# A sample group's recurrence over four MLP blocks instead of two, with padded weight rows and states laid out by half heads

## The edit

The recurrence goes over the up halves of blocks 1, 2, 3 and 4, four units (two heads) in each: retention in 1 and 2, HGRN2 in 3 and 4. A unit has eight up groups instead of four. There are four state buffers instead of five, all in other places, since fewer tiles of the output projection's operand are done with by then; the head norm and gate go by two heads per block. The state inputs and outputs are laid out so that a unit has 4 KB in a row per partition (before: 512 bytes in a row). The weight inputs have a gap of 256 bytes after every 8 KB. The blocks with recurrence keep two of the eight PSUM banks out of the up half's rotation, so now four of them do. In the beginning of the MLP stage one ScalarE copy comes before a norm instead of after it.

```diff
-SAMPLE = (3, 4)
+SAMPLE = (1, 2, 3, 4)
...
-    sret = din("sret", [16, 4, 128, 128])
+    sret = din("sret", [4, 2, 128, 8, 128])
...
-    w_out = din("w_out", [128, 8, D])
-    w_up = din("w_up", [8, 128, 8, 512])
-    w_down = din("w_down", [8, 128, 4, D])
+    w_out = din("w_out", [128, 4, ROW + GAP])          # ROW = 2048, GAP = 64
+    w_up = din("w_up", [8, 128, 2, ROW + GAP])
+    w_down = din("w_down", [8, 128, 2, ROW + GAP])
...  # SyncE
-                sp.dma_start(out=S0f[u % 5], in_=src[8 * half:8 * half + 8, h, :, :].rearrange("j p v -> p j v")).then_inc(d_s0[u % 5], 16)
+                sp.dma_start(out=S0f[u % 4], in_=src[h, half]).then_inc(d_s0[u % 4], 16)
...
-                if n == 16 * SAMPLE[0] - 8:
-                    for u in range(5):
+                if n in (16, 17, 18):
+                    for u in {16: (0, 3), 17: (1,), 18: (2,)}[n]:
                         load_state(u)
-                for half in range(2):
-                    u = n - 16 * SAMPLE[half] - 7
-                    if 0 <= u < 8:
-                        if u >= 1 and 8 * half + u + 4 < 16:
-                            load_state(8 * half + u + 4)
-                        store_state(8 * half + u)
-                    if u == 8 and half == 0:
-                        load_state(12)
+                u, part = divmod(n - 16 * SAMPLE[0] - 8, 2)
+                r, s = u % 8, u // 8
+                if part == 0 and 0 <= s < 4 and r < 4:
+                    store_state(4 * s + r)
+                if part == 0 and u >= 1 and 0 <= (u - 1) // 8 < 3 and (u - 1) % 8 < 4:
+                    load_state(4 * ((u - 1) // 8) + (u - 1) % 8 + 4)
...  # GpSimd's staging
-                    g.dma_start(out=wu_s[n], in_=w_up[n]).then_inc(d_stu, 16)
+                    g.dma_start(out=wu_s[n].rearrange("p (a k) n -> p a (k n)", a=2), in_=w_up[n, :, :, 0:ROW]).then_inc(d_stu, 16)
...  # TensorE, up
-                        u = 8 * SAMPLE.index(b) + cb
+                        u = 4 * SAMPLE.index(b) + cb // 2
...
-                        sample_out(u)
+                        if cb % 2 == 0:
+                            sample_out(u)
...
-                        if b in SAMPLE and f % 2:
-                            sample_update(u, f // 2 % 2)
+                        if b in SAMPLE and f % 4 == 3:
+                            sample_update(u, f // 4 % 2)
...  # ScalarE
-                        if f % 4 == 2 and u < u0 + 7:
+                        if f % 8 == 4 and u < 4 * s + 3:
                             sample_cast(u + 1)
-                        if b == SAMPLE[0] and f % 4 == 2 and f >= 6:
+                        if s < 2 and f % 8 == 2 and f >= 8:
                             sample_decay(u - 1)
```

More of the change, by code:

```diff
@@ L21 @@
 GAM = [1.0 - 2.0 ** (-5.0 - h) for h in range(4)]
+ROW = 2048
+GAP = 64
 SBUF_BASE = 16640
@@ L96, in build_nc @@
     shp = dout("shp", [4, 128, 128])
-    srs = dout("srs", [16, 4, 128, 128])
-    shs = dout("shs", [16, 4, 128, 128])
+    srs = dout("srs", [4, 2, 128, 8, 128])
+    shs = dout("shs", [4, 2, 128, 8, 128])
     wu_s = nc.dram_tensor("wu_s", [8, 128, 8, 512], BF16, kind="Internal").ap()
@@ L133, in build_nc @@
         sqh = A("sqh", [512], BF16)
+        at_t1 = A.at
         t1r = A("t1r", [512], F32)
         t1h = A("t1h", [512], F32)
+        at_rsr = A.at
         rsr = A("rsr", [512], F32)
@@ L179, in build_nc @@
         A2 = Places(nc, at_ogT)
[L180 to L184, removed]
+        S0f = [A2(f"S0f{k}", [8, 128], F32) for k in range(3)]
+        assert A2.at <= at_ogT + 8 * 6 * 128 * 2
+        S0f.append(Places(nc, at_S)("S0f3", [8, 128], F32))
+        S0b = [Places(nc, at)(f"S0b{k}", [8, 128], BF16) for k, at in enumerate((at_rsr, at_rsr + 2048))]
+        Vexp = [Places(nc, at)(f"Vexp{k}", [8, 128], BF16) for k, at in enumerate((at_t1, at_t1 + 2048))]
         A3 = Places(nc, at_win)
@@ L286, in build_nc @@
         a_c = sem("a_c")
-        d_s0 = [sem(f"d_s0_{k}") for k in range(5)]
-        d_s1 = [sem(f"d_s1_{k}") for k in range(5)]
+        d_s0 = [sem(f"d_s0_{k}") for k in range(4)]
+        d_s1 = [sem(f"d_s1_{k}") for k in range(4)]
+        a_sqs = sem("a_sqs")
+        p_sss = sem("p_sss")
+        v_t1s = sem("v_t1s")
+        a_ls = sem("a_ls")
+        a_rs = sem("a_rs")
+        g_ogs = sem("g_ogs")
         a_s0b = sem("a_s0b")
@@ L390, in load_state @@
                 src = (sret, shg)[u // 8]
-                if u >= 5:
-                    sp.wait_ge(d_s1[u % 5], 16 * (u // 5))
-                elif u == 4:
+                if u >= 4:
+                    sp.wait_ge(d_s1[u % 4], 16 * (u // 4))
+                elif u == 3:
                     sp.wait_ge(d_st, 32)
-                elif u == 0:
-                    sp.wait_ge(p_pm, 9)
-                sp.dma_start(out=S0f[u % 5], in_=src[8 * half:8 * half + 8, h, :, :].rearrange("j p v -> p j v")).then_inc(d_s0[u % 5], 16)
+                else:
+                    sp.wait_ge(p_pm, 2 * u + 2)
+                sp.dma_start(out=S0f[u % 4], in_=src[h, half]).then_inc(d_s0[u % 4], 16)
             def store_state(u):
@@ L407, in store_state @@
                     sp.wait_ge(v_s1, u - 7)
-                sp.dma_start(out=dst[8 * half:8 * half + 8, h, :, :].rearrange("j p v -> p j v"), in_=S0f[u % 5]).then_inc(d_s1[u % 5], 16)
+                sp.dma_start(out=dst[h, half], in_=S0f[u % 4]).then_inc(d_s1[u % 4], 16)
             def uses(b, l):
@@ L485, in _ @@
             sp.wait_ge(d_st, 32)
-            for k in range(5):
-                sp.wait_ge(d_s1[k], 16 * len(range(k, 16, 5)))
+            for k in range(4):
+                sp.wait_ge(d_s1[k], 16 * 4)
             for b in (NB - 2, NB - 1):
@@ L569, in _, with normed_sample @@
                     stage(2 * i - 1)
+            def normed_sample(s):
+                h = 2 * (s % 2)
+                g.wait_ge(v_t1s, s + 1)
+                g.wait_ge(a_rs, s + 1)
+                g.tensor_tensor(out=ogT[:, NT - 1, 4 * (s // 2) + h:4 * (s // 2) + h + 2, :], in0=heads(t1r)[:, 0:2, :],
+                                in1=heads(rsr)[:, 0:2, :], op=ALU.mult).then_inc(g_ogs, 1)
             def expanded(u, k):
@@ L574, in expanded @@
                 src = vp[0] if u < 8 else vph[0]
-                if u == 0:
-                    g.wait_ge(p_pm, 12)
                 if u >= 2:
                     g.wait_ge(p_us, 2 * (u - 2) + k + 1)
+                else:
+                    g.wait_ge(g_ogr, 16)
+                    g.wait_ge(g_ogh, 16)
+                if u >= 4 and u % 4 == 0:
+                    g.wait_ge(g_ogs, u // 4)
                 g.tensor_tensor(out=Vexp[u % 2][:, 4 * k:4 * k + 4, :], in0=bc_last(rowm[:, s0:s0 + 4], 128),
@@ L586, in _ @@
                 if b in SAMPLE:
-                    u0 = 8 * SAMPLE.index(b)
+                    u0 = 4 * SAMPLE.index(b)
                     expanded(u0, 0)
@@ L600, in _ @@
                                     op=ALU.mult).then_inc(g_aT, 1)
-                    if b in SAMPLE and f < 28:
-                        expanded(u0 + f // 4 + 1, f // 2 % 2)
+                    if b in SAMPLE and f < 24 and f % 4 == 3:
+                        expanded(u0 + f // 8 + 1, f // 4 % 2)
                 if b in SAMPLE:
-                    (normed_ret if b == SAMPLE[0] else normed_hg)(NT - 1)
+                    normed_sample(SAMPLE.index(b))
         @block.tensor
@@ L770, in out_proj @@
                 if i == NT - 1:
-                    pe.wait_ge(g_ogr, NT)
-                    pe.wait_ge(g_ogh, NT)
+                    pe.wait_ge(g_ogs, 4)
                 for half in range(2):
@@ L790, in out_proj @@
                         else:
-                            pe.wait_ge(v_t1r if b - 1 == SAMPLE[0] else v_t1h, NT)
-                            pe.wait_ge(a_lr if b - 1 == SAMPLE[0] else a_lh, NT)
+                            pe.wait_ge(v_t1s, SAMPLE.index(b - 1) + 1)
+                            pe.wait_ge(a_ls, SAMPLE.index(b - 1) + 1)
                     elif half == 0:
@@ L841, in sample_update @@
                 pe.wait_ge(g_vx, 2 * u + k + 1)
-                if u % 8 or k:
+                if u % 4 or k:
                     pe.wait_ge(v_us, 2 * u + k)
@@ L845, in sample_update, with sample_sums @@
                           start=True, stop=True).then_inc(p_us, 1)
[L847 to L856, removed]
+            def sample_sums(s):
+                pe.wait_ge(v_us, 8 * s + 8)
+                pe.wait_ge(a_sqs, s + 1)
+                sq = (sqr if s < 2 else sqh)[:, 0:256]
+                mm = pe.matmul(ps[7][:, 0:256], lhsT=ones, rhs=sq, start=True, stop=s >= 2)
+                if s < 2:
+                    mm = pe.matmul(ps[7][:, 0:256], lhsT=ones[0:2, :], rhs=epsr[0:2, 1, 256 * s:256 * s + 256], start=False, stop=True)
+                mm.then_inc(p_sss, 1)
             def up_begin():
@@ L1126, in _, with gated_sample @@
                     normed(i + 2)
+            def gated_sample(s):
```

(78 more changed lines are left out.)

6 lines of the change are left out of this document (3 added, 3 removed).

## The computation

```python
# per head, o and the new state, from the state s0 (zero for the prompt, an input for the samples)
A = jnp.einsum('bhtd,bhsd->bhts', qb, kb) * decay          # (B: with a decay for each d)
o = jnp.einsum('bhts,bhsv->bhtv', A, vb) + jnp.einsum('bhtd,bhdv->bhtv', qb * jnp.exp(b), S)
S_new = S * jnp.exp(b_last)[..., None] + jnp.einsum('bhsd,bhsv->bhdv', k_dec, vb)
# after the mixer
xs = xs + (head_rmsnorm(o, w) * gate) @ w_out              # both groups of heads side by side
xs = xs + jnp.square(jax.nn.relu(rmsnorm(xs, norm_ffn_w) @ w_up)) @ w_down
# y = rmsnorm(xs, final_norm_w); the new states are outputs, too
```

## Where the time went without the edit

| what (core 1, the slowest of the profiled execution) | value |
|---|---|
| time of the profiled execution | 988.09 us |
| span of core 1 (all cores: 969.0 to 986.5) | 986.5 us |
| TensorE busy | 891.6 us, 90% |
| VectorE / ScalarE / GpSimd busy | 453.1 / 433.3 / 288.2 us |
| hardware DMA queue: packets, MB, share of 16 engines | 59540, 166.47, 51.5% |
| software DMA queue (the staging): packets, MB, share | 848, 18.88, 17.0% |
| granted TensorE clock, mean of core 1 | 0.965 |

### Its profile

One profiled execution on the slowest core, in us unless ns is written; L12 is line 12 of the kernel. 1 busy time (PEld: TensorE's weight loads), 2 busy tenths in 40 slices (PEclk: granted clock), 3 DMA queues, 4 the chain that ended last, 5 costly groups with the idle time before them and its releaser, 6 DMA issues.

```text
span 986.5 us, 20066 instructions; the slowest of 8 cores (969.0 to 986.5 us)
## 1 busy us (share of the span) xinstructions
PE 891.6 (90%) x7007; PEld 544.5 (55%) x7007; DVE 453.1 (46%) x682; ACT 433.3 (44%) x776; POOL 288.2 (29%) x305
## 2 busy tenths in 40 slices
PE   0569988989699999799999999999998999889996
PEld 0527756667476677375446544654554445544762
DVE  3477774876477886721224113421354117721512
ACT  2126765876467877533115212421374124422321
POOL 0014543654344554222003200310154105610220
PEclk9759998999899999999999999999998999999999
DMA  8972999899950002958347934796478975995791
GB/s 258 337 261 49 119 120 130 108 119 127 124 105 24 24 2 78 326 195 277 129 171 229 309 145 172 227 306 249 156 219 266 306 265 195 246 332 202 219 361 81
DMA packets 60484, 186.62 MB, mean 189 GB/s; under 512 B 4386, under 2 KB 38306, under 8 KB 45220
## 3 DMA queue, kind: packets, MB, share of 16 engines
q1 hardware_dynamic: 59540, 166.47, 51.5%
q0 software_dynamic: 848, 18.88, 17.0%
HBM read 186.38 MB, written 36.70 MB: 226 GB/s over the span
## 4 chain that ended last, share of the span: by engine, by line
PE 63%; DMA 16%; issue 7%; ACT 7%; DVE 4%; POOL 1%; SPq 0%; DVEq 0%; ACTq 0%; POOLq 0%
PE ps L927 24%; PE ps L907 18%; PE ps L624 9%; DMA wf<-w_in 6%; PE ps L800 6%; DMA xt<-x 5%; DMA shs<-S0f 3%; PE ps L628 2%; DMA srs<-S0f 2%; ACT hT L1269 1%; PE ps L873 1%; POOL Sr L531 1%; DVE rt L1047 1%; DMA S0f<-sret 1%; DVE rt L1048 1%
## 5 line engine op out<-in xcount | busy, mean ns | idle before, releaser
L927 PE MATMUL ps<-wring,aT 128*128 128x512 bf16 x1088 | 239.6, 379 | 0.0
L907 PE MATMUL ps<-h2T,wring 128*128 128x384 bf16 (+1 forms) x1488 | 238.3, 320 | 0.0
L907 PEld LDWEIGHTS ps<-h2T,wring 128*128 128x128 bf16 x1488 | 145.7, 99 | 84.5 <-issue 4.5
L599 POOL TENSOR_TENSOR aT<-rl 128x384 bf16<-128x384 f32 (+1 forms) x96 | 80.5, 839 | 379.7 <-ACT rl L1437 379.3
L927 PEld LDWEIGHTS ps<-wring,aT 128*128 128x128 bf16 x1088 | 106.1, 98 | 126.1 <-issue 0.2
L624 PE MATMUL ps<-hT,win 128*128 128x128 bf16 x2176 | 143.1, 227 | 33.4 <-ACT hT L1269 13.8
L1437 ACT ACTIVATE rl<-ps 128x384 f32<-128x384 f32 (+1 forms) x192 | 89.6, 472 | 154.1 <-PE ps L907 151.6
L624 PEld LDWEIGHTS ps<-hT,win 128*128 128x128 bf16 x2176 | 134.0, 102 | 42.0 <-issue 41.8
L628 PE MATMUL ps<-win,hT 128*128 128x512 bf16 x544 | 134.0, 391 | 10.8 <-DVE win L979 10.8
L1170 DVE TENSOR_TENSOR aT<-rl 128x384 bf16<-128x384 f32 (+1 forms) x96 | 66.8, 704 | 127.1 <-ACT rl L1437 126.4
L628 PEld LDWEIGHTS ps<-win,hT 128*128 128x128 bf16 x544 | 50.6, 100 | 71.1 <-issue 17.8
(11 more groups left out here) (128 smaller groups left out, 1071.7 us busy)
## 6 DMA issues: line engine op xcount, KB each, us to landing
wring<-wu_s SPq DMA_DIRECT2D x48, 1024.0 KB, 6.0
wring<-wd_s SPq DMA_DIRECT2D x48, 1024.0 KB, 10.5
wf<-w_in SPq DMA_DIRECT2D x16, 1024.0 KB, 10.6
xt<-x SPq DMA_DIRECT2D x17, 512.0 KB, 11.8
Xb<-x SPq DMA_DIRECT2D x17, 512.0 KB, 10.8
y<-Xb SPq DMA_DIRECT2D x17, 512.0 KB, 9.2
wu_s<-w_up POOLq DMA_DIRECT2D x8, 1024.0 KB, 19.9
wd_s<-w_down POOLq DMA_DIRECT2D x8, 1024.0 KB, 29.1
```

Of the source, the lines that this page charges most:

```text
L599: g.tensor_tensor(out=aT[:, f, 0:n], in0=rl[m % 4][:, 0:n], in1=rl[m % 4][:, 0:n], op=ALU.mult).then_inc(g_aT, 1)
L907: mm = pe.matmul(ps[bank][:, 0:n], lhsT=wup[w % NR][:, kc, (f % 4) * 128:(f % 4 + 1) * 128], rhs=h2T[:, kc, 0:n], start=kc == 0, stop=kc == 7)
L927: mm = pe.matmul(ps[2 * l + half], lhsT=aT[:, 4 * q + f, l * 128:(l + 1) * 128], rhs=wdn[w % NR][:, f, half * 512:(half + 1) * 512], start ...
```

## On the chip

Run time went down by 2.4%.

The changed kernel takes 959.82 us (median of four runs, 958.98 to 960.42), against 983.13 us for the kernel before beside it. The ratio is 0.9763, with a 95% interval of 0.9737 to 0.9789: 23.3 us faster. On this chip some executions of any kernel show a lower granted clock on the cores of one die and take longer; all ratios and medians in this document are of the executions without that.

The account below looks back on a forecast made before the run. The prediction took TensorE to set the pace of the MLP stage, with the mixer held up by a load of x behind weight staging. 984 - 17 (MLP) - 13 (mixer) = 954 us, between 938 and 971.

Parts of the forecast that it names:

- The predicted 17 us: MLP up stages: spreading over four blocks with doubled time between half heads saves 17 us, keeping only the added work.
- the other 18.6 us of the two up stages: Two MLP up stages with recurrence: 18.6 of 30.8 us extra are waits for a state store and the load behind it.
- the lower clock: Two up stages with recurrence: TensorE is granted 0.94 and 0.97 of its clock because of the waits there.
- 12.2 us for products and updates: MLP up stages: sixteen state products at 0.34 us and thirty-two updates at 0.21 us remain, spread over four blocks.
- the 1.6 us kept for new waits at the beginnings of blocks: MLP stage: an allowance of 1.6 us for new waits at block beginnings, within the minus 17 us.
- The mixer's 13 us: Mixer: half of TensorE's idle time, 13 us, is won when separated weight rows let loads of x through.
- what the prediction expected of the packets: Weights' staging in the mixer: few long packets become many short ones, loads of x get turns between; same bytes moved.
- half of 27.1 us of idle time on core 1: Mixer: TensorE idle 27.1 of 240 us while one load of x took 45.27 us; half counted as won.
- the forecast to the other side: Staging and MLP: short packets cost more, nine staging tiles grow 3 us each, DMA contention in four blocks; 995 us, slower 0.03.

## Looking back

### Why the prediction was right, and where its terms were off

The prediction said 954 us, 938 to 971, as 984 - 17 (MLP) - 13 (mixer). The kernel took 959.8 us, against 983.1 us.

**The main cause of the gain: with eight up groups per unit instead of four, TensorE never waits in the MLP stage.** The stage went from 546.1 to 557.3 us over the cores (mean 550.2) to 537.0 to 537.2 us. With the spreading and the states' old layout it was 537.1 us too; with the new layout and no spreading 546.2 us, and the time of that kernel didn't measurably change (ratio 0.9987, 0.9965 to 1.0009). It is the spreading, not the rows of 4 KB. The predicted 17 us lies between the 13.1 us of the mean core and the 20.2 us by which the up stages of the slowest cores shrank. That its size came out is in part luck: the sum took all time that was not matmuls for waits for transfers, and the spreading removed it all, whatever its cause.

**The step that fell: that the other 18.6 us of the two up stages were waits for a store of states and the load behind it.** Those were the smaller part, and on some cores nothing. With the transfers cut to an eighth the stage still took 545.9 us on every core. So of the 13.1 us in the mean, 4.3 us (0 to 11 by core) hung on transfers of 8 to 10 us that were due every four up groups, and 8.8 us, the same on every core, on the engines' order: ScalarE cast the next unit's states after the relu of the third group and, at times, a norm; TensorE needed them one group, 1.3 us, later, and waited 14 times, 6.5 to 7.4 us in all with small transfers; the 14 products behind these waits took 0.34 us and not 0.18. Casting two groups earlier brought back 3.3 us, and then VectorE's additions were late in the HGRN2 block (4.8 us in three waits on most cores). On the slowest core, core 1, the 20.2 us were 13.5 us of waits for the cast, some of them lengthened by a late store, 2.2 us of slower products, and a rest of 4.5 us, which goes with the clock. After its longest stops TensorE was granted the lower level for a while, and 16 up matmuls took 5.14 us there and not 2.62. From 700 to 880 us the clock was 0.97 to 0.99 on the three cores with waits of 3 us, and 1.00 on the other five; here the prediction, which put the lower clock down to the waits, was right. The prediction took the long pieces of DMA in the chain of one core as the cause on all of them; the lines of TensorE's waits named ScalarE's cast. The change gives each of the three, the transfer, the cast and the addition, twice the time, and with it no wait of TensorE is left in the MLP on any core.

**The added work was counted a little too high.** The prediction kept 12.2 us for products and updates. The four up stages of 44.24 us hold 4 x 2.64 = 10.6 us of it. The products' 0.34 us had been read right behind a wait; without one they take 0.18 us, sometimes with 0.06 us for the first matmul. And the 1.6 us kept for new waits at the beginnings of blocks were not needed.

**The mixer's 13 us were about 5 to 8.** The direction was right: without the gaps, and all else as changed, the mixer took 399.8 us in the mean, with them 394.0 and 395.5 us on the same chip, and the time's ratio was 0.9847, not 0.9763. So was what the prediction expected of the packets: the staging wrote 576 of 32 KB, each of which took 4.5 to 4.7 us in the median of a core, and with the gaps 4,608 of 4 KB at 0.46 to 0.54 us (the profile counts 272 small ones on top of either), for the same 18.88 MB and the same share of the DMA engines (17.0% and 16.9%). The longest landing of a tile of x fell from 28.6 to 46.0 us, by core, to 16.5 to 17.8 us. The Trainium skill says in "DMA: Bandwidth & Descriptors", in the section "Queues, rings and completion order", that a DMA engine takes turns between its queues packet by packet, a packet there being several descriptors. The trace fits this rule: with short packets in one queue the worst landing in the other falls to less than half in the mean of the cores (37.8 to 17.2 us). What was sized wrongly is how much TensorE's idle time had to do with those loads: the prediction took half of 27.1 us of idle time on core 1 for the price of a load of x that stood in the chain for 45.27 us. Such a load was in the chain of core 1, and one of 41 us in that of core 0, but in no other core's: x is fetched two tiles ahead, and a tile takes 18.9 us (the same run of 32 matmuls starts at 111.32 and at 130.20 us in the changed kernel). Most of the idle time in this stretch is TensorE stopping inside a run of matmuls, for up to 8.5 us and without a wait for any engine or load of data; of the 27.1 us it was 11.1 us. Of these stops the gaps remove some 4 us (18.1 us in the mean core without them; 13.7 and 14.8 us with them), and the others stay. The traces show what ends each of them, a packet of instructions; the last section has the figures.

**A term that was missing: 3.2 us at the entry of the MLP.** The exchange of a copy and a norm on ScalarE was listed as part of the change, and the sum gave it nothing. The stretch from the first output projection to the up matmuls went from 28.2 to 25.0 us in the mean; with the old order alone put back it took 28.4 us. The copy of the second tile had stood behind the norm of a third tile whose residual was not there yet, and TensorE waited for the copy.

**What of the forecast to the other side did not come.** The prediction's way to a slower kernel was that many short packets lengthen the staging and crowd four blocks. They did not lengthen the staging in a way that matters: the median transfer of the up and of the down weights took 21.0 and 25.8 us to landing, against 19.9 and 29.1 us. The DMA share of 0.79 to 0.81 in the four up stages made transfers of states no quicker (8.5 to 10.5 us), but a unit is now due only every 11.1 us, and TensorE waits for none.

### What to carry to other kernels

When work is woven into a stream of matmuls, give each step of it (transfer, cast, product, addition) an interval longer than the longest of them with what stands ahead of it in its engine's order; making one step faster or earlier can merely show the next, as it did here. Read who releases TensorE on a quiet core as well as on the slowest: what both have is the order of the engines, what only one has is contention. And when bulk traffic in one queue delays small urgent loads in another, look at the length of its packets: a gap in the source, which keeps rows from being joined, is enough to shorten them. Idle time of TensorE without a releaser is worth a look at the DMA packets that carry instructions.

### What the runs showed of the hardware

- Rows of 512 bytes or of 4 KB made no difference to the landing of a 512 KB transfer of states in the spread kernel (9.4 to 10.6 us and 8.5 to 10.5 us), though the hardware queue had 59540 packets with the first and 30868 with the second. In the unspread kernel, where a load and a store follow each other at once, the cores differed less with the longer rows (MLP at 545.8 to 547.5 us, not 546.1 to 557.3), but that is one profile of each, and the transfers did not land sooner. The Trainium skill gives 512 bytes as the smallest transfer at line rate ("DMA: Bandwidth & Descriptors", "Specifications"). The landing times of the spread kernels agree with it, the single packets less so: one of 512 bytes took 27 ns in the median and one of 4,096 bytes 159 ns, which is 19 and 26 GB/s for an engine.
- While the weights are staged, TensorE stops in the middle of runs of matmuls and waits for nothing that the profile names, 10.6 to 18.7 us per core with gaps and 11.1 to 24.6 us without, and some of these stops are followed by matmuls at a lower granted clock. In the windows of core 5 of the changed kernel below, TensorE is busy at clock 1.00, stops for 2.6 us, and then runs at 0.63 in the mean over 4.66 us, so for most of that at the lower of its two levels, 1.2 GHz and not 2.4 (the last columns are clock, DMA share, which passes 1.00 where packets of one engine overlap in the record, and GB/s).

```profile
176.16:179.70 3.54, 3.54 (x65) 3.51 (x63) 3.54 (x8) 2.36 (x5) 3.08 (x4) 1.00 1.07 134
179.73:182.34 2.61, 0.06 (x2) 0.00 (x1) 0.15 (x1) 0.00 (x0) 0.00 (x0) 1.00 0.89 201
182.34:187.00 4.66, 4.66 (x55) 4.66 (x55) 1.28 (x2) 0.70 (x2) 1.04 (x1) 0.63 1.03 117
```

- These stops are TensorE waiting for its own instructions. The profile has a DMA queue of the kind "instruction" whose data comes in 59 packets of 16 KB, one to 258 of TensorE's records in the trace:

```profile
q8 instruction: 59, 0.97, 0.4%
```

  In the traces of all eight kernels, 64 cores together, TensorE stopped 353 times for more than 1 us between two matmuls without a semaphore to wait for, all of them from 112 to 280 us, while the staging ran (its first packet at 94, its last at 289 us). Each of the 353 stops ended 0.7 to 1.6 us after one of these packets had ended, though the packets come some 11 us apart. The stop in the windows above, for one, lasts from 179.79 to 182.34 us, and the packet from 179.39 to 181.11 us. Such a stop lasted 3.0 us in the mean without gaps and 2.4 us with them, 5.5 of them on a core in both cases, and none comes once the staging is over. That the instruction packets were late because they stood behind staging packets of 4.6 us, and later of 0.5 us, fits all of this; when they were asked for, the traces don't show.

- A core whose profile was undisturbed in the MLP repeated its stages exactly: 44.24 us four times over on one core, and 537.0 to 537.3 us of MLP on all 32 cores of the four kernels that had the recurrence spread. Where TensorE's waits are gone, the cores don't differ by more than this.
